# Turn work of VectorE in front of its weight residues, and rotations in single instructions

## The chip, the cores and the metric

The kernel runs on one core of a Trainium2 chip. The metric is the device time of one execution in microseconds; three runs were timed before the change.

## The reference, cut to what matters

Two different blocks follow each other, each with two layers, on 512 tokens of width 1024. Each layer normalises x, projects it with wide weights, runs attention and gated branches, and adds the result of an output projection to x. What matters here are the attention heads of both blocks: queries and keys are normalised per head and rotated before the scores.

```python
# block 1 (_mla): 8 heads, 96 wide, of which the last 32 columns are rotated
q = _rmsnorm(q, q_g)
k = _rmsnorm(k, k_g)
q = jnp.concatenate([q[..., :MLA_NOPE], _apply_rope(q[..., MLA_NOPE:], cos, sin)], axis=-1)
k = jnp.concatenate([k[..., :MLA_NOPE], _apply_rope(k[..., MLA_NOPE:], cos, sin)], axis=-1)
o = _chunk_causal_attention(q, k, v)
# block 2 (hybrid_layer): 6 + 6 heads of 64, all columns rotated, and 4 heads on a memory
qa = rope(rms_norm(to_heads(a_q, N_HEADS_MOBA), qk_g[0]))
ka = rope(rms_norm(to_heads(a_k, N_HEADS_MOBA), qk_g[1]))
qb = rope(rms_norm(to_heads(b_q, N_HEADS_DIL), qk_g[2]))
kb = rope(rms_norm(to_heads(b_k, N_HEADS_DIL), qk_g[3]))
qm = rms_norm(to_heads(m_q, N_HEADS_MEM), qk_g[4])
km = rms_norm(to_heads(m_k, N_HEADS_MEM), qk_g[5])
```

In block 1 there is also a spatial gating branch, whose layer norm of `vn` stands in the same piece of code as the head preparation.

## The kernel before

**Weights.** All projections are one long series of weight steps. A step is a strip of 128 rows of a weight matrix, 256 to 512 columns wide. SyncE loads two strips at a time into one of four slots of `raw`. ScalarE rounds a strip to `w_hi` (L1044), VectorE subtracts and stores the residue `w_lo` (L1367), and TensorE multiplies in three passes, activation high by weight high, high by low, low by high, for each of up to four PSUM banks (L699), that is 12 matmuls a step. `w_hi` and `w_lo` have a ring of four slots (`RING`), so that step s can be rounded only when TensorE has used step s - 4. A `Splitter` on ScalarE and one on VectorE do this work in order; `split.beside(group, k)` brings it to three steps ahead of step k of a group (`AHEAD`), and `split_beside` (L1016) does the same in the attention sequences, where it also evicts a group that ends in the step.

**Every engine's order is written out by hand.** An engine executes its instructions in the order in which the program issues them, and a wait stops everything behind it. Work that has no fixed place is a Python generator; each `next` on it issues the instructions up to its next `yield`, here called a turn.

**Head preparation.** `head_norm` (L1411) sums squares that ScalarE has computed (one tile a turn; ScalarE keeps two tiles of squares), `inverse_roots` (L1434) finds the inverse roots in 12 small instructions in one turn, and then each tile is multiplied, one a turn. `rotate` (L1452) makes four small tables in one turn, does four products in two turns (L1466) and a subtraction and an addition in one (L1470, L1471).

**Block 1.** `prepare` holds statistics and layer norm of `vn`, the head norms of q and k, gain products (L1688) and rotations, and ends with `heads_done` (L1474), for which TensorE waits before it transposes heads (L754). `alongside` (L1478) deals it out beside the groups `u` and `za`, eight weight steps each, two turns after each residue; then `zb` takes three turns a step, and before its step 5 the rest is drained.

**Attention.** A `Stream` (L508) lists the steps: each handles up to two key tiles of one block of 128 queries of one pair of heads. Block 1 has 24 steps, block 2 has 44. TensorE, in each: transposes or scores that begin (L754, L766), then filler, which is (weight step, bank) pieces of the following projections, and then the transposes of the probabilities (L783), for which VectorE must have scaled them (L1534). ScalarE rounds weights, takes exponentials (L1091), evicts the transposes (L1105) and only then does `after_step`, with the squares of two tiles. VectorE first does what begins (copies qT and kT L1502 and L1506, scores with mask L1522, scaling), then residues and evictions, then `extra(n)`. In block 1 `extra` is `beside_ya`, with work in steps 0 to 4. In block 2 it is `beside_steps`: two turns of `b_heads`, two of `m_heads` once `mq` has ended (step 11), and the gating of outputs. In block 2 the group `bv` ends in step 6 and `mq` in step 11; VectorE evicts both (L1407), and the next group's first pieces are in the same step and need the banks.

Of the kernel before, what the change touches and what calls it, by code (L numbers as in the profile page):

```python
# [151 lines left out]
def hybrid_kernel(nc, w, out, stack):  # L152
# [26 lines left out]
    def at(name, shape, dt, offset):  # L179
        return nc.alloc_sbuf_tensor_at(name, shape, dt, offset=offset)  # L180
# [65 lines left out]
    za = at("za", [P, 4, T], F32, Y + 32 * KB)  # L246
# [3 lines left out]
    u = at("u", [P, 4, T], F32, A)  # L250
# [175 lines left out]
    def gi_of(*key):  # L426
        return gindex[key]
# [54 lines left out]
    def flat_2(name):  # L482

        return mq_flat if name == "mq" else kinds[name][:, :, :, :].rearrange("p t h d -> p t (h d)")
# [531 lines left out]
    def split_beside(split, a, n, evict_beside):  # L1016

        for gi in a.side[n][1]:
            split.to(first_step[gi] + groups[gi].K)
            if evict_beside:  # L1020
                evict_beside(gi)
        done = [s for part, _ in a.side[:n + 1] for s, _ in part]
        if done:
            split.to(done[-1] + 1 + AHEAD)
# [325 lines left out]
    def _(dve):  # L1350
# [3 lines left out]
        def mark(ins):  # L1354
            ins.then_inc(vector_done, 1)
            marks[0] += 1

        def settle():

            dve.wait_ge(vector_done, marks[0])  # L1360
# [39 lines left out]
        def evict(gi, dst):  # L1400
            split.through(gi)
            evict_now(gi, dst)
# [49 lines left out]
        def rotate(tile, d0, half, gain, cos, sin, table, tmp):  # L1452


            heads = tile.shape[2]
            x1, x2 = tile[:, :, :, d0:d0 + half], tile[:, :, :, d0 + half:d0 + 2 * half]
            g1 = gain[:, d0:d0 + half].unsqueeze(1).to_broadcast([P, NT, half])
            g2 = gain[:, d0 + half:d0 + 2 * half].unsqueeze(1).to_broadcast([P, NT, half])
            settle()
            for i, (trig, g) in enumerate(((cos, g1), (sin, g2), (sin, g1), (cos, g2))):  # L1460
                mark(dve.tensor_tensor(table[:, i, :, :], trig, g, ALU.mult))
            settle()
            yield
            for i, xx in enumerate((x1, x2, x1, x2)):
                t4 = table[:, i, :, :].unsqueeze(2).to_broadcast([P, NT, heads, half])
                mark(dve.tensor_tensor(tmp[i][:, :, :, :], xx, t4, ALU.mult))  # L1466
                if i % 2:
                    yield
            settle()
            mark(dve.tensor_tensor(x1, tmp[0][:, :, :, :], tmp[1][:, :, :, :], ALU.subtract))  # L1470
            mark(dve.tensor_tensor(x2, tmp[2][:, :, :, :], tmp[3][:, :, :, :], ALU.add))  # L1471
            yield

# [4 lines left out]
        def alongside(work, gis, per_step, at_end=None, drain=True):  # L1478

            for gi in gis:  # L1480
                for kk in range(groups[gi].K):
                    split.beside(gi, kk)
                    for _ in range(per_step):
                        next(work, None)
                if at_end:
                    at_end(gi)
            if drain:
                for _ in work:
                    pass

        def begin(a, what, *of):
            if what == "turn":
                turned(a, *of)
            elif what == "scores":
                scores(a, *of)
            else:
                scaled(a, *of)
# [42 lines left out]
        def evicted_out(a, g, evict_out):  # L1540
            evict_out(g, aux_wait_full(dve, a.key("O", g)), read_of(a.key("O", g)))

        def attention(a, evict_out, evict_beside, extra, drain=None):

            for n, (m, _, _) in enumerate(a.steps):
                for event in a.begin[n] + a.middle.get(n, []):
                    if drain and event[0] == "turn":
                        drain(event[1])
                    begin(a, *event)
                split_beside(split, a, n, evict_beside)  # L1550
                extra(n)
                g = m // NT
                if g and n == a.first_step_of(g):
                    evicted_out(a, g - 1, evict_out)
# [34 lines left out]
        def block_1(l):  # L1589
# [109 lines left out]

            a = attention_1(l)  # L1700
            work = prepare()
            alongside(work, [gi_of(1, l, n) for n in ("u", "za")], 2, at_end, False)

            def sum_out(g):
                key = (1, l, "sv", g)
# [223 lines left out]
        def block_2(l):  # L1929
            split.through(gi_of(2, l, "aq"))  # L1930
            evict(gi_of(2, l, "ak"), lambda b: flat_2("ak")[:, b, :])

            def kind_heads(a, gain):
                qq, kk = kinds[a + "q"], kinds[a + "k"]
                yield from head_norm([tile[:, t, :, :] for tile in (qq, kk) for t in range(NT)])
                for tile, g in ((qq, gain), (kk, gain + 1)):
                    yield from rotate(tile, 0, HD // 2, gain_2[:, l, g, :], cos2[:, :, :], sin2[:, :, :],
                                      table_2, rope_2)
                heads_done()

            def memory_heads():
                tiles = ([mq_tok[:, t, :, :] for t in range(NT)] + [mkv[:, t, 0, :, :] for t in range(NMEM // P)])
                yield from head_norm(tiles)
                settle()
                for n, tile in enumerate(tiles):
                    g = gain_2[:, l, 4 if n < NT else 5, :].unsqueeze(1).to_broadcast([P, EH, HD])
                    mark(dve.tensor_tensor(tile, tile, g, ALU.mult))
                    yield
                heads_done()

            def beside_2(gi):
                evict_now(gi, lambda b: flat_2(group_key[gi][2])[:, b, :])

            def at_end(gi):
                if gi == gi_of(2, l, "bq"):
                    evict_now(gi, lambda b: flat_2("bq")[:, b, :])

            a = attention_2(l)
            gate_at, _, lo_at = y2_plan(a)

            def gate_name(kk):
                return ("ag", "bg", "mg")[kk // 3]

            def out_2(g, bank, read):

                if g < 5:
                    dve.tensor_copy(y2_place(g), bank[:, :]).then_inc(read, 1)
                else:
                    wait_gemm_read(dve, gi_of(2, l, gate_name(g)), g % 3)
                    dve.tensor_tensor(y2_place(g), bank[:, :], gates_T[gate_name(g)][:, g % 3, :], ALU.mult)\  # L1970
                       .then_inc(read, 1)

            def gate_y2(kk):
                wait_gemm_read(dve, gi_of(2, l, gate_name(kk)), kk % 3)
                aux_wait_read(dve, a.key("O", kk))
                dve.tensor_tensor(y2_place(kk), y2_place(kk), gates_T[gate_name(kk)][:, kk % 3, :], ALU.mult)\
                   .then_inc(y2_ready, 1)

            def part_y2(kk):
                dve.wait_ge(y2_hi_ready, KD * l + kk + 1)  # L1980
                hi, lo = y2_parts(kk)
                dve.tensor_tensor(lo, y2_place(kk), hi.bitcast(F32), ALU.subtract).then_inc(y2_lo_ready, 1)

            dve.wait_ge(keys_zeroed, 1)
            a_heads, b_heads, m_heads = kind_heads("a", 0), kind_heads("b", 2), memory_heads()
            alongside(a_heads, [gi_of(2, l, n) for n in ("av", "bq")], 2, at_end)
            for kk in range(KD):
                for event in a.lead.get(kk, []):
                    begin(a, *event)
                split.beside(gi_of(2, l, "bk"), kk)  # L1990

            def drain(g):
                for _ in b_heads if g == FIRST_B else m_heads if g == FIRST_M else ():
                    pass

            n_m = a.step_that_ends(2, l, "mq")

            def beside_steps(n):
                for work in [b_heads] + [m_heads] * (n > n_m):
                    next(work, None)  # L2000
                    next(work, None)
                if n in gate_at:
                    gate_y2(gate_at[n])
                if n in lo_at:
                    part_y2(lo_at[n])

            def evict_tokens(gi):
                if group_key[gi][2] in ("bv", "mq"):
                    beside_2(gi)

            attention(a, out_2, evict_tokens, beside_steps, drain)
            evicted_out(a, 7, out_2)
            part_y2(7)
            tail(2, l)
# [119 lines left out]
```

## Time and profile before

| | us |
|---|---|
| three timed runs | 1673.45, 1673.48, 1674.01 (median 1673.48) |
| profiled execution | 1672.92 |
| its span | 1671.1 |
| TensorE matmuls busy | 1601.1 (96%) |
| weight loads of TensorE | 1317.0 (79%) |
| VectorE busy | 993.0 (59%) |
| ScalarE busy | 730.1 (44%) |
| GpSimd busy | 48.1 (3%) |

In the profile, times are microseconds from the span's start. PE is TensorE's matmuls, PEld its weight loads, DVE is VectorE, ACT is ScalarE, POOL is GpSimd; L1367 is a line of the kernel. Busy time of matmuls is modelled at the end of each, and they overlap. A wait is put down to whatever released it last.

### The profile page before, as it was taken

What the parts mean: (1) busy time and instruction counts of PE and PEld (TensorE: products, weight loads), DVE (VectorE), ACT (ScalarE), POOL (GpSimd) and SP (SyncE); (2) the same over time, 40 slices, a digit from 0 to 9 for tenths busy, and PEclk for the clock granted to TensorE, in tenths of its full rate; (3) what the DMA queues carried; (4) which work ended last, traced back from release to release, by engine and by line L of the source; (5) the groups of instructions that cost most, each with busy time, mean ns of one, the idle gap of its engine ahead of it and who ended that gap; (6) DMA issues with size and microseconds to landing.
All of it is one profiled execution on the core that took longest, in us unless ns stands there. A gap on an engine that the chain in (4) does not pass through costs nothing.

```text
span 1671.1 us, 21692 instructions
## 1 busy us (share of the span) xinstructions
PE 1601.1 (96%) x8121; PEld 1317.0 (79%) x8121; DVE 993.0 (59%) x2214; ACT 730.1 (44%) x1503; POOL 48.1 (3%) x76
## 2 busy tenths in 40 slices
PE   6999999999999999999999999999989999998999
PEld 6887778788887887777788887998766789975677
DVE  4597655444344488756443445487876555688663
ACT  4444444333233443543433334435456554344662
POOL 0000001000001000001000001000000010000000
PEclk9999999999999999999999999999999999999999
DMA  7332122333333332112333232331112223211121
GB/s 221 88 88 75 51 64 64 101 89 89 102 98 95 93 90 76 51 51 77 88 89 101 89 126 82 104 86 54 57 29 73 91 87 95 79 51 42 35 76 63
DMA packets 80884, 136.24 MB, mean 82 GB/s; under 512 B 8190, under 2 KB 33420, under 8 KB 80780
## 3 DMA queue, kind: packets, MB, share of 16 engines
q1 hardware_dynamic: 77264, 129.48, 26.0%
q10 hardware_dynamic: 3516, 5.37, 1.0%
q8 instruction: 65, 1.06, 0.3%
q14 instruction: 39, 0.32, 0.1%
HBM read 132.74 MB, written 2.10 MB: 81 GB/s over the span
## 4 chain that ended last, share of the span: by engine, by line
PE 75%; DVE 17%; ACT 5%; issue 2%; DMA 0%; ACTq 0%; POOL 0%; DVEq 0%
PE gemm_bank L699 61%; PE aux_bank L766 4%; PE aux_bank L795 3%; DVE w_lo L1367 3%; PE aux_bank L783 3%; DVE rope L1466 2%; ACT w_hi L1044 1%; PE aux_bank L754 1%; DVE head_sums L1419 1%; DVE probs L1522 1%; ACT probs L1091 1%; DVE kT L1506 1%; DVE probs L1534 1%; PE aux_bank L671 1%; PE aux_bank L730 1%
## 5 line engine op out<-in xcount | busy, mean ns | idle before, releaser
L1044 ACT ACTIVATE w_hi<-raw 128x512 fp32r<-128x512 f32 (+3 forms) x524 | 305.6, 587 | 669.6 <-PE gemm_bank L699 668.2
L1367 DVE TENSOR_TENSOR w_lo<-raw,w_hi 128x512 fp32r<-128x512 f32 (+3 forms) x524 | 330.3, 636 | 442.6 <-ACT w_hi L1044 441.0
L699 PE MATMUL gemm_bank<-act_hi,w_hi 128*128 128x512 f32 x768 | 316.5, 412 | 7.9 <-DVE mq_flat L1407 3.8
L699 PE MATMUL gemm_bank<-act_hi,w_lo 128*128 128x512 f32 x768 | 300.4, 391 | 0.0
L699 PE MATMUL gemm_bank<-act_lo,w_hi 128*128 128x512 f32 x768 | 299.8, 390 | 0.0
L699 PE MATMUL gemm_bank<-w_hi,act_hi 128*128 128x384 f32 (+3 forms) x736 | 269.6, 366 | 6.1 <-DVE bq L1407 2.9
L699 PE MATMUL gemm_bank<-w_lo,act_hi 128*128 128x384 f32 (+3 forms) x736 | 257.6, 350 | 0.0
L699 PE MATMUL gemm_bank<-w_hi,act_lo 128*128 128x384 f32 (+3 forms) x736 | 257.4, 350 | 0.0
L699 PEld LDWEIGHTS gemm_bank<-act_hi,w_hi 128*128 128x128 f32 x768 | 144.7, 188 | 43.8 <-issue 11.2
L699 PEld LDWEIGHTS gemm_bank<-act_lo,w_hi 128*128 128x128 f32 x768 | 144.8, 189 | 31.8 <-issue 2.9
L699 PEld LDWEIGHTS gemm_bank<-act_hi,w_lo 128*128 128x128 f32 x768 | 144.4, 188 | 31.0
L699 PEld LDWEIGHTS gemm_bank<-w_hi,act_hi 128*128 128x128 f32 x736 | 139.4, 189 | 23.9 <-issue 9.7
L699 PEld LDWEIGHTS gemm_bank<-w_lo,act_hi 128*128 128x128 f32 x736 | 139.4, 189 | 11.3 <-issue 1.9
L699 PEld LDWEIGHTS gemm_bank<-w_hi,act_lo 128*128 128x128 f32 x736 | 139.1, 189 | 9.7
L766 PE MATMUL aux_bank<-kT,qT 128*128 128x256 f32 (+7 forms) x384 | 121.6, 435 | 5.9 <-DVE kT L1506 4.8
L1105 ACT ACTIVATE probsT<-aux_bank 128x256 f32<-128x256 f32 (+1 forms) x136 | 71.8, 528 | 114.3 <-PE aux_bank L783 113.5
L1091 ACT ACTIVATE probs<-probs,neg_max 128x128 f32<-128x128 f32 (+2 forms) x192 | 104.2, 544 | 35.6 <-DVE neg_max L1522 35.2
L783 PE MATMUL aux_bank<-ident,probs 128*128 128x128 f32 x464 | 75.7, 279 | 14.4 <-DVE probs L1534 14.2
L766 PEld LDWEIGHTS aux_bank<-kT,qT 128*128 128x128 f32 (+1 forms) x384 | 64.2, 193 | 27.5 <-DVE kT L1506 9.2
L783 PEld LDWEIGHTS aux_bank<-ident,probs 128*128 128x128 f32 x464 | 56.3, 141 | 37.0 <-DVE probs L1534 21.0
L699 PE MATMUL gemm_bank<-y_hi,w_hi 128*128 128x512 f32 x192 | 74.8, 390 | 0.3 <-ACT gate L1225 0.3
L699 PE MATMUL gemm_bank<-y_hi,w_lo 128*128 128x512 f32 x192 | 74.7, 389 | 0.0
(287 smaller groups left out, 2087.9 us busy)
## 6 DMA issues: line engine op xcount, KB each, us to landing
raw<-in_w_in SPq DMA_DIRECT2D x104, 512.0 KB, 3.6
raw<-in_w_in SPq DMA_DIRECT2D x64, 384.0 KB, 3.3
raw<-in_w_out SPq DMA_DIRECT2D x32, 512.0 KB, 3.7
raw<-in_w_branch SPq DMA_DIRECT2D x24, 512.0 KB, 3.7
raw<-in_w_mem_kv SPq DMA_DIRECT2D x8, 512.0 KB, 3.6
raw<-in_w_in SPq DMA_DIRECT2D x16, 256.0 KB, 2.8
raw<-in_w_in SPq DMA_DIRECT2D x8, 416.0 KB, 4.7
x<-in_x SPq DMA_DIRECT2D x4, 512.0 KB, 5.2
```

Source lines behind the costliest of these rows:

```text
L671: last = pe.transpose(bank[0:rows, t * P:(t + 1) * P], source(t, kk), ident[:, :])
L699: last = pe.matmul(o, a, c, start=begin and n == 0, stop=end and n == 2)
L730: last = pe.transpose(bank[:, t * P:(t + 1) * P], source[:, t, kk * P:(kk + 1) * P], ident[:, :])
L754: last = pe.transpose(bank[0:kind.rows, t * P:(t + 1) * P], of(h, t), ident[:, :])
L766: pe.matmul(bank[:, 0:n_keys * P], a.qT_of(g, x)[:, i * P:(i + 1) * P], a.kT_of(g, x)[:, 0:n_keys * P], start=True, stop=True).then_inc(fu ...
L783: last = pe.transpose(bank[:, c:c + P], probs[a.where][m % 3][:, x, j * P:(j + 1) * P], ident[:, :])
L795: last = pe.matmul(bank[x * HD:(x + 1) * HD, kind.first_i(j) * P:T], kind.v_of(a.head(g, x), j), a.probsT_of(g, x, j), start=(j == 0), sto ...
L1044: act.activation(w_hi[:, s % RING, 0:n], raw[:, p % RAW, kk % PIECE, 0:n], ACT.Copy)\
L1091: act.activation(rows, rows, ACT.Exp, bias=neg_max[:, c:c + 1], scale=-1.0, accum_out=row_sum[:, c:c + 1]).then_inc(probs_ready, 1)
L1105: act.activation(a.turned_to(m, j0, j1), bank[:, 0:2 * (j1 - j0) * P].rearrange("p (x j s) -> p x j s", x=2, s=P), ACT.Copy)\
L1367: dve.tensor_tensor(w_lo[:, s % RING, 0:n], raw[:, p % RAW, kk % PIECE, 0:n], w_hi[:, s % RING, 0:n].bitcast(F32), ALU.subtract).then_inc( ...
L1466: mark(dve.tensor_tensor(tmp[i][:, :, :, :], xx, t4, ALU.mult))
```

## The change

Four edits, all on VectorE's instruction order; no instruction is added or removed. `rotate` yields after each of its six wide instructions instead of after each pair (seven turns instead of four). `attention` calls `extra(n)` ahead of `split_beside`, in both blocks. `prepare` is dealt out in three turns a weight step beside `u` and `za` instead of two. In block 2, `b_heads` gets two turns a step up to step 4 and four from step 5.

```diff
--- before.py
+++ after.py
@@ -1464,10 +1464,10 @@
             for i, xx in enumerate((x1, x2, x1, x2)):
                 t4 = table[:, i, :, :].unsqueeze(2).to_broadcast([P, NT, heads, half])
                 mark(dve.tensor_tensor(tmp[i][:, :, :, :], xx, t4, ALU.mult))
-                if i % 2:
-                    yield
+                yield
             settle()
             mark(dve.tensor_tensor(x1, tmp[0][:, :, :, :], tmp[1][:, :, :, :], ALU.subtract))
+            yield
             mark(dve.tensor_tensor(x2, tmp[2][:, :, :, :], tmp[3][:, :, :, :], ALU.add))
             yield
 
@@ -1547,8 +1547,8 @@
                     if drain and event[0] == "turn":
                         drain(event[1])
                     begin(a, *event)
+                extra(n)
                 split_beside(split, a, n, evict_beside)
-                extra(n)
                 g = m // NT
                 if g and n == a.first_step_of(g):
                     evicted_out(a, g - 1, evict_out)
@@ -1699,7 +1699,7 @@
 
             a = attention_1(l)
             work = prepare()
-            alongside(work, [gi_of(1, l, n) for n in ("u", "za")], 2, at_end, False)
+            alongside(work, [gi_of(1, l, n) for n in ("u", "za")], 3, at_end, False)
 
             def sum_out(g):
                 key = (1, l, "sv", g)
@@ -1996,9 +1996,11 @@
             n_m = a.step_that_ends(2, l, "mq")
 
             def beside_steps(n):
-                for work in [b_heads] + [m_heads] * (n > n_m):
-                    next(work, None)
-                    next(work, None)
+                for _ in range(2 if n < 5 else 4):
+                    next(b_heads, None)
+                if n > n_m:
+                    for _ in range(2):
+                        next(m_heads, None)
                 if n in gate_at:
                     gate_y2(gate_at[n])
                 if n in lo_at:
```

## Rows read from the trace of the kernel before

**Rows 1.** The page's first part: busy time, share of the span, instructions.

```profile
PE 1601.1 (96%) x8121; PEld 1317.0 (79%) x8121; DVE 993.0 (59%) x2214; ACT 730.1 (44%) x1503; POOL 48.1 (3%) x76
```

**Rows 2.** TensorE's waits, whole span: line <- releaser: us in total, times, longest.

```profile
PE aux_bank L783 <- DVE probs L1534: 14.2, 12, 2.0
...
PE gemm_bank L699 <- DVE w_lo L1367: 4.7, 8, 1.1
PE gemm_bank L699 <- DVE mq_flat L1407: 3.8, 2, 2.7
...
PE aux_bank L754 <- DVEq L1476: 3.2, 2, 1.6
```

**Rows 3.** Windows of 40 us: length, busy of each engine, clock, DMA share, GB/s.

```profile
80.00:120.00 40.00, 39.77 (x176) 32.58 (x174) 37.44 (x72) 17.14 (x27) 1.21 (x2) 1.00 0.28 79
```

**Rows 4.** Timeline of TensorE in block 1: start, duration, work [idle before <- releaser].

```profile
78.67 0.48 PE L699 MATMUL gemm_bank<-act_hi,w_hi 128*128 128x512 f32 x1
...
120.08 0.50 PE L699 MATMUL gemm_bank<-act_hi,w_hi 128*128 128x512 f32 x1 [0.31 <-DVE w_lo L1367]
...
139.34 0.64 PE L754 MATMUL aux_bank<-ident,q 128*96 128x128 f32 x4 [1.61 <-DVEq L1476]
```

**Rows 5.** Timeline of VectorE beside u and za, first layer.

```profile
88.63 0.95 DVE L1419 TENSOR_REDUCE head_sums<-sq 128x8 f32<-128x768 f32 x1 [0.93 <-ACT sq L1064]
...
91.35 0.95 DVE L1419 TENSOR_REDUCE head_sums<-sq 128x8 f32<-128x768 f32 x1 [0.30 <-ACT sq L1064]
...
98.26 0.19 DVE L1438 TENSOR_SCALAR head_sums<-head_sums 128x64 f32<-128x64 f32 x1
...
101.28 0.96 DVE L1430 TENSOR_TENSOR q<-q,head_rstd 128x768 f32<-128x768 f32 x1
102.15 0.68 DVE L1367 TENSOR_TENSOR w_lo<-raw,w_hi 128x512 fp32r<-128x512 f32 x1
102.75 1.82 DVE L1430 TENSOR_TENSOR q<-q,head_rstd 128x768 f32<-128x768 f32 x2
...
111.24 1.92 DVE L1669 TENSOR_SCALAR vn<-vn,mean_var,rstd 128x512 f32<-128x512 f32 x4
113.19 2.50 DVE L1674 TENSOR_TENSOR vn<-vn,ln_g 128x512 f32<-128x512 f32 x4
```

**Rows 6.** Timelines: a square on ScalarE, and a residue of VectorE, block 1.

```profile
95.93 0.83 ACT L1064 ACTIVATE sq<-k 128x768 f32<-128x768 f32 x1
...
169.28 0.69 DVE L1367 TENSOR_TENSOR w_lo<-raw,w_hi 128x512 fp32r<-128x512 f32 x1 [0.60 <-ACT w_hi L1044]
```

**Rows 7.** Timeline of VectorE in block 2's attention, first layer.

```profile
1146.32 1.01 DVE L1419 TENSOR_REDUCE head_sums<-sq 128x6 f32<-128x384 f32 x2 [1.32 <-ACT sq L1064]
...
1166.46 1.02 DVE L1430 TENSOR_TENSOR bq<-bq,head_rstd 128x384 f32<-128x384 f32 x2
...
1168.94 1.94 DVE L1407 COPY bv<-gemm_bank 128x384 f32<-128x384 f32 x4
...
1183.48 3.56 DVE L1466 TENSOR_TENSOR rope<-bq,table 128x768 f32<-128x768 f32 x4
...
1212.09 0.74 DVE L1419 TENSOR_REDUCE head_sums<-sq 128x4 f32<-128x256 f32 x2 [1.29 <-ACT sq L1064]
```

**Rows 8.** Timeline of TensorE in the attention of both blocks, first layers.

```profile
172.23 0.66 PE L783 MATMUL aux_bank<-ident,probs 128*128 128x128 f32 x4 [0.99 <-DVE probs L1534]
...
1169.64 0.36 PE L699 MATMUL gemm_bank<-w_hi,act_hi 128*128 128x256 f32 x1 [0.81 <-DVE bv L1407]
...
1188.09 0.71 PE L783 MATMUL aux_bank<-ident,probs 128*128 128x128 f32 x4 [1.84 <-DVE probs L1534]
```

**Rows 9.** Windows of 2 us after that wait; the clock follows POOL.

```profile
1188.00:1190.00 2.00, 1.91 (x9) 1.64 (x9) 2.00 (x8) 1.36 (x5) 0.00 (x0) 0.64 0.03 2
1190.00:1192.00 2.00, 2.00 (x10) 1.91 (x9) 1.97 (x6) 0.00 (x0) 0.00 (x0) 0.51 0.56 194
```

## What the change is expected to do

> **What bounds the kernel now.** I read the busy times first: TensorE is busy 96% of the span and VectorE 59% [rows 1]. TensorE is the bound, so a change on VectorE counts only where TensorE waits for VectorE, now or after it. The waits of TensorE come next [rows 2]: 14.2 us for normalised probabilities, 4.7 for weight residues (w_lo), 3.8 for the eviction of `mq`, 3.2 for the end of the head preparation. These are what the edits can win. Then I looked for where VectorE has no room: in 80 to 120 us, the `u` and `za` projections, it is busy 37.4 of 40 us [rows 3]. The average of 59% hides this. The 2 us windows show four clock drops, at 528, 1188, 1508 and 1536 us; in one the granted clock is near 0.5 (1.2 GHz of 2.4) for some 3 us, right after TensorE waited 1.84 us [rows 8, 9].
>
> **Edit 1, three turns per weight step beside `u` and `za` (L1702), with rotations cut finer.** TensorE starts `u` at 78.67; from there to the 16th step (120.08, with 0.31 of wait) a weight step takes 2.72 us [rows 4]. Before turn work of step k, VectorE subtracts the residue of step k+3, so turn work of one step delays the residue of k+4, which TensorE wants 4 steps after its start. Advances from one instruction to the next [rows 5]: a residue 0.60, a normalising product 0.87 and a head sum, as long, the same; the inverse roots 3.02 (98.26 to 101.28); the layer norm 1.95, then 2.5 twice; a gain product, as wide as a residue, 0.6. With two turns a head step costs 0.60 + 2 x 0.87 = 2.34, under 2.72; with three 3.21, over it. The same generator is then laid out in threes:
> - u0 ends with the first head sum, 87.0. u1: residue, three sums; these wait for ScalarE's squares as they do now (idle 0.93, 0.30) and the third ends at 92.2. Residue 5 comes at 92.8, wanted at 92.27: TensorE waits 0.7.
> - u2: three sums, 95.8; residue 6 at 96.4, wanted 95.7: waits 0.9.
> - u3: the eighth sum needs ScalarE, which first rounds step 9 and for that needs step 5 used; the rounding (some 0.5) plus the square of 0.83 take 1.3 us [rows 6], so the sum ends about 98.4. Roots 3.0, first product 0.9, residue 7 at 102.9, wanted 99.3: waits 3.7.
> - u4, u5: residue + three products (3.2 each) against 2.72: waits 0.5 and 0.5. u6: one product, an empty turn, the first norm pass, residue 10 at 112.75: waits 0.7.
> - u7: both other norm passes and a gain product, 5.6, then residue 11 at 118.95, wanted 115.6: waits 3.5. TensorE starts step 11 at 119.1.
> - From za1 on a turn is 0.6, three are 1.8 plus 0.6: under 2.72. VectorE gains ground, no more waits, and the heads are done near 136, during za7, not at 139.
>
> TensorE reaches the first turn of a head pair after step 20: 119.1 + 10 x 2.72 = 146.3. Now it gets there at 139.34, its waits of 0.31, 0.7 and 1.61 (and small gaps) included [rows 2, 4]. So 10.5 us of waits replace 3.5: **+7.0 us** a layer, +14.0 for two (the second layer's times repeat the first's, 511.6 us later). Adding no DMA, the edit moves none past another; the weight loads wait for residues, which come later, and four raw slots keep them ahead. If VectorE were much idler than this row of 80 to 120 says, the edit would cost 0, and it could win at most the 3.5 us a layer that TensorE waits here now; if every turn waited for squares as in u1, up to 2 us more per layer.
>
> **The clock after the long waits.** The wait of 1.84 us was followed by a drop, others of 1.6 us [rows 4] and 1.9 us were not; the new ones of 3.5 to 3.7 us are longer than all of these. A drop loses 0.36 x 2 + 0.49 x 2 = 1.7 us [rows 9]. After the wait at step 7 VectorE is the limit anyway and swallows it; after step 11 TensorE is: +1.7 a layer, **+3.4** (bounds 0 and +10 for six new drops; -5 if the three old ones in block 2 go and none comes). The Trainium skill, "TensorE: Matmul & The Clock Gate", Part 1, states that the halved clock is the default of an idle array and that work releases it. By a drop after each wait above 3 us, half hidden, the sum holds; by no drops it would be 3.4 lower. The trace agrees that a drop follows a wait, but not after every wait.
>
> **Edit 2, `extra(n)` ahead of the residues.** In block 1 it touches steps 0 to 4. At 169.3 VectorE idles 0.6 before a residue [rows 6] and TensorE waits 1.0 soon after for probabilities [rows 8]; the products now fill that idle time: **-0.6** a layer, -1.2 (bounds -2 and +1). In block 2 it is the other way round in the steps whose extra work needs ScalarE's squares of the same step: steps 0, 2, 12 and 14 now idle 1.32, 1.40, 1.01 and 1.29 with the residues already behind them (first and last of the four in [rows 7]). After the change the residues stand behind this wait and the next scale and turn behind the residues. Residues of 384 columns advance 0.47: 0.94 (two) at step 0, 0.5, 0.5 and 0.5 at the others, and TensorE waits for the following probabilities or kT at each: **+2.4** a layer.
>
> **Edit 3, four turns of `b_heads` from step 5.** Step 5 has two more products (0.93), step 6 three products and the tables (2.3), and all stand now ahead of the eviction of `bv`, which starts at 1168.94 with TensorE already waiting 0.81 [rows 7, 8]. **+3.2.** From step 7 the four turns are ropes of 0.87 each, 3.5 a step as step 9 has now [rows 7], but three steps in a row. By then TensorE is 4.6 late. VectorE: block output 1178.2, scale 1179.0, ropes and residues 1183.2, scale and scores 1185.3, step 8 1189.2, step 9 1193.5, scale 1194.4. TensorE wants these probabilities at 1186.25 + 4.6 = 1190.85 and waits 3.6, not 1.84 [rows 8]: **+1.8**. After that the rotations are over and `mq` is evicted at once: **-1.1** in the first layer, -2.7 in the second (3.8 in two waits, the longest 2.7) [rows 2]. Sum 6.3 and 4.7: **+11.0**. Bounds: -4 (all four waits gone, no new one) and +16 (each layer 8).
>
> **Edit 4, the finer cut beside `av` and `bq`** (two turns kept): 31 turns fit in 32, the last addition ends 0.1 us before the eviction of `bq` starts now; residues come a bit earlier: -0.3 in all (bounds -1 and +1).
>
> **Sum against the profiled execution:** 1672.92 (span 1671.1 and 1.8 around it) + 14.0 + 3.4 - 1.2 + 11.0 - 0.3 = 1699.8. The median shown is 0.6 above that execution, so **1700 us**.
>
> **Rivals.**
> - *A: only the preparation in block 1 hurts.* In block 2 the work merely moves within a stretch in which VectorE is nearly full, and what waits earlier isn't waited for later. For it: TensorE's waits after 1188 fall on the same engine. Against: the idle time before the head sums is lost, not moved. 1673.5 + 14 + 3.4 - 1.5 = 1689.
> - *B: only block 2 hurts*; the lead of three residues covers the preparation. Against: 3.21 over 2.72 and a root block of 3.0 use it up. 1673.5 + 11 - 1.5 = 1683.
> - *C: faster.* One mechanism: VectorE's idle time ahead of residues and evictions takes up the extra work, so its 3.5 us rope blocks no longer stand ahead of the scaling. The waits of 1.84 and 1.0 twice each, 1.1 and 2.7 for `mq`, 1.6 twice for the heads go: about -12, 1661. It decides if residues stay a full step ahead of TensorE in u3 and u7; the layout says they are 3.7 and 3.5 us late.
> - *D: worse.* As forecast, but each of four more long waits brings a drop that isn't hidden (6.8), and every turn of head sums waits for its square (4): 1711.
>
> **How the numbers follow.** Forecast 0.55, A 0.19, B 0.08, C 0.06, D 0.10, nothing moves 0.02. A measurement of this kernel can tell 0.2% (3.3 us). The range reaches below A (1689, less the 4 us of its own doubt) to 1685, leaving B and C out, and up to D: 1710. Faster 0.06, same 0.02, slower 0.92.
>
> **What would show it.** In the changed profile, TensorE's waits for w_lo rise from 4.7 to some 20 us, with two of 3 us or more per layer, before steps 7 and 11; the wait for the end of the heads is gone; the turn of the first pair starts near 146. In block 2 the wait for `bv` rises from 0.8 to about 4 a layer, that for `mq` goes, that before the tenth step's transposes doubles. Were w_lo still near 5 us, the first edit's term would be wrong; were the `bv` wait unchanged, the third's.

## The result, and the profile after

Four executions of the changed kernel took 1703.29 to 1705.31 us, median **1704.48**; the kernel before took 1673.57 beside it. The ratio is 1.0183, with an interval of 1.0170 to 1.0195: the change costs 30.9 us. The profiled execution took 1704.26, its span 1702.5. The forecast was 1700, the range 1685 to 1710. One execution of a later kernel, the one with the residues first in the steps that wait for squares, took 2025.23 at a mean granted clock of 0.751, where its three others have 0.984 to 0.986, and is left out of that kernel's numbers.

The page's first part after the change:

```profile
PE 1616.4 (95%) x8121; PEld 1328.0 (78%) x8121; DVE 993.5 (58%) x2214; ACT 730.0 (43%) x1503; POOL 48.6 (3%) x76
```

Against [rows 1] no engine has more instructions, and VectorE is busy for as long as before. TensorE's busy time grew by 15.3 us for the same matmuls. With no matmul added, that goes with a lower clock: the mean granted clock of the four executions is 0.984 to 0.986, that of the kernel before was 0.996 (the windows are below); the other 16 us are idle time. Where they lie is seen in TensorE's waits over the whole span (line <- releaser: us in total, times, longest):

```profile
PE gemm_bank L699 <- DVE w_lo L1367: 21.5, 14, 3.8
PE aux_bank L783 <- DVE probs L1534: 12.3, 10, 2.0
...
PE gemm_bank L699 <- DVE bv L1407: 8.4, 2, 4.2
...
PE gemm_bank L699 <- DVE bq L1407: 3.9, 2, 2.0
```

Beside [rows 2]: residues 4.7 to 21.5, probabilities 14.2 to 12.3. The waits for `mq` (3.8) and for the end of the heads (3.2) are gone. The wait for `bv`, 0.81 in the first layer before [rows 8], is 8.4 in two. The 40 us window that answers to [rows 3], TensorE first, its clock after POOL:

```profile
80.00:120.00 40.00, 32.41 (x130) 25.04 (x130) 36.11 (x68) 15.10 (x23) 1.21 (x2) 0.95 0.20 54
```

TensorE was busy for 39.77 of these 40 us; now it is for 32.41, with 46 matmuls fewer. VectorE is as full as before. It did not get slower, it does other things first. TensorE's timeline there, as in [rows 4] (start, duration, work, [idle before <- releaser]):

```profile
92.38 0.50 PE L699 MATMUL gemm_bank<-act_hi,w_hi 128*128 128x512 f32 x1 [0.38 <-DVE w_lo L1367]
...
95.96 0.50 PE L699 MATMUL gemm_bank<-act_hi,w_hi 128*128 128x512 f32 x1 [0.54 <-DVE w_lo L1367]
...
102.54 0.79 PE L699 MATMUL gemm_bank<-act_hi,w_hi 128*128 128x512 f32 x1 [3.56 <-DVE w_lo L1367]
...
118.52 0.50 PE L699 MATMUL gemm_bank<-act_hi,w_hi 128*128 128x512 f32 x1 [3.10 <-DVE w_lo L1367]
...
147.78 0.60 PE L754 MATMUL aux_bank<-ident,q 128*96 128x128 f32 x4
```

And VectorE's beside it, where [rows 5] had one or two products between residues:

```profile
96.91 0.95 DVE L1419 TENSOR_REDUCE head_sums<-sq 128x8 f32<-128x768 f32 x1 [1.01 <-ACT sq L1064]
...
100.92 0.96 DVE L1430 TENSOR_TENSOR q<-q,head_rstd 128x768 f32<-128x768 f32 x1
101.80 0.69 DVE L1367 TENSOR_TENSOR w_lo<-raw,w_hi 128x512 fp32r<-128x512 f32 x1
...
112.24 2.49 DVE L1674 TENSOR_TENSOR vn<-vn,ln_g 128x512 f32<-128x512 f32 x4
114.76 2.49 DVE L1678 TENSOR_TENSOR vn<-vn,ln_b 128x512 f32<-128x512 f32 x4
117.18 0.68 DVE L1688 TENSOR_TENSOR q<-q,gain_q 128x512 f32<-128x512 f32 x1
117.78 0.68 DVE L1367 TENSOR_TENSOR w_lo<-raw,w_hi 128x512 fp32r<-128x512 f32 x1
```

Both long waits read straight off this. A sum that must wait 1.01 for ScalarE, the inverse roots and a product stand ahead of the residue at 101.80, and TensorE starts 0.05 us after it ends. Two norm passes and a gain product, 5.6 us of one turn triple, stand ahead of the residue at 117.78. The chain of waits says the same: it leaves TensorE during `u` for VectorE (start, us, what):

```profile
85.88 0.69 PE gemm_bank L699 x3
...
92.38 3.05 PE gemm_bank L699 x12
...
101.80 0.69 DVE w_lo L1367
...
112.32 2.42 DVE vn L1674 x4
...
117.86 0.61 DVE w_lo L1367
...
118.52 1.50 PE gemm_bank L699 x4
```

From 95.5 to 118.5 it has no matmul. In block 2, VectorE (the first layer, beside [rows 7]):

```profile
1161.61 1.01 DVE L1419 TENSOR_REDUCE head_sums<-sq 128x6 f32<-128x384 f32 x2 [4.02 <-ACT sq L1064]
1162.53 1.02 DVE L1367 TENSOR_TENSOR w_lo<-raw,w_hi 128x384 fp32r<-128x384 f32 x2
...
1186.57 1.49 DVE L1430 TENSOR_TENSOR bk<-bk,head_rstd 128x384 f32<-128x384 f32 x3
...
1189.02 1.95 DVE L1407 COPY bv<-gemm_bank 128x384 f32<-128x384 f32 x4
...
1206.81 2.69 DVE L1466 TENSOR_TENSOR rope<-bk,table 128x768 f32<-128x768 f32 x3
1209.53 0.96 DVE L1469 TENSOR_TENSOR bk<-rope,rope 128x768 f32<-128x768 f32 x1
1210.40 0.89 DVE L1367 TENSOR_TENSOR w_lo<-raw,w_hi 128x256 fp32r<-128x256 f32 x2
```

The squares' wait was 1.32 with the residues behind it; it is 4.02 now and stands in front of two residues. `bv` is evicted after the products, and the residues at 1210.40 come after four rotation instructions. TensorE beside them, as in [rows 8]:

```profile
1189.73 0.55 PE L699 MATMUL gemm_bank<-w_hi,act_hi 128*128 128x256 f32 x1 [4.18 <-DVE bv L1407]
...
1210.88 0.39 PE L699 MATMUL gemm_bank<-w_hi,act_hi 128*128 128x256 f32 x1 [2.24 <-DVE w_lo L1367]
...
1212.34 1.12 PE L783 MATMUL aux_bank<-ident,probs 128*128 128x128 f32 x4 [0.83 <-DVE probs L1534]
```

Windows of 2 us behind these waits (granted clock after POOL), as in [rows 9]:

```profile
1188.00:1190.00 2.00, 0.27 (x1) 0.30 (x2) 1.93 (x8) 0.00 (x0) 0.00 (x0) 0.50 0.00 0
1190.00:1192.00 2.00, 2.00 (x8) 1.35 (x9) 1.30 (x4) 0.00 (x0) 0.00 (x0) 0.50 0.00 0
...
1212.00:1214.00 2.00, 1.66 (x6) 1.58 (x7) 1.96 (x7) 1.40 (x5) 0.00 (x0) 0.50 0.54 189
1214.00:1216.00 2.00, 2.00 (x8) 1.73 (x8) 1.78 (x8) 0.09 (x1) 0.00 (x0) 0.50 0.24 39
```

**A ledger.** I laid the two traces side by side at marks that both have (the first transposes or the first value product of a pair) and took by how much each comes later than before. "Clock lost" is (1 - clock) x 2 us summed over the 2 us windows below full; part of it falls under waits, and the last few us of the span are left out.

| stretch | forecast | layer 1 | layer 2 |
|---|---|---|---|
| preparation, up to the first heads of block 1 | +8.7 | +9.0 | +9.5 |
| attention of block 1 | -0.6 | -0.9 | -1.0 |
| block 2, first heads to second turn | +0.9 | +0.9 | +0.8 |
| up to value product 0 (`bv`, a square) | +3.7 | +4.5 | +4.5 |
| value product 0 to 1 | +0.7 / -0.9 | +3.4 | +0.7 |
| the rest | +0.9 | +1.5 | -0.2 |

The layers add 18.4 and 14.3, places without an edit -1.2, in all 31.4, the difference of the spans. Clock lost is 27.3 us in 11 drops, 6.8 in four before.

### The profile page after: what moved, and what is told of

The parts are those of the page before. It is cut to its first block, busy times and chain, and to the rows that moved or that the text cites. A ratio compares the mean times of both kernels' runs of the same rounds, so it can differ in the third digit from the quotient of the medians.

```text
span 1702.5 us, 21690 instructions
## 1 busy us (share of the span) xinstructions
PE 1616.4 (95%) x8121; PEld 1328.0 (78%) x8121; DVE 993.5 (58%) x2214; ACT 730.0 (43%) x1503; POOL 48.6 (3%) x76
## 4 chain that ended last, share of the span: by engine, by line
PE 76%; DVE 16%; ACT 5%; issue 2%; DMA 0%; ACTq 0%; POOL 0%; DVEq 0%
PE gemm_bank L699 62%; PE aux_bank L766 4%; PE aux_bank L795 3%; DVE w_lo L1367 3%; PE aux_bank L783 2%; DVE rope L1466 2%; DVE head_sums L1419 1%; ACT w_hi L1044 1%; DVE probs L1522 1%; ACT probs L1091 1%; DVE probs L1534 1%; PE aux_bank L754 1%; DVE kT L1506 1%; PE aux_bank L730 1%; PE aux_bank L671 1%
## 5 line engine op out<-in xcount | busy, mean ns | idle before, releaser
L699 PE MATMUL gemm_bank<-act_hi,w_hi 128*128 128x512 f32 x768 | 321.5, 419 | 16.7 <-DVE w_lo L1367 14.4
L699 PE MATMUL gemm_bank<-act_lo,w_hi 128*128 128x512 f32 x768 | 303.5, 395 | 0.0
L783 PE MATMUL aux_bank<-ident,probs 128*128 128x128 f32 x464 | 75.8, 279 | 12.4 <-DVE probs L1534 12.3
```

The source lines that it names most:

```text
L699: last = pe.matmul(o, a, c, start=begin and n == 0, stop=end and n == 2)
L783: last = pe.transpose(bank[:, c:c + P], probs[a.where][m % 3][:, x, j * P:(j + 1) * P], ident[:, :])
```

## The experiments

Each states its edit against the kernel before (b) or the changed one (c). "Shift" is the ledger's quantity.

**The parts alone.** Edit 1 with its cut in block 1 only (b):

```diff
-                if i % 2:
+                if i % 2 or d0:          # d0 > 0 only in block 1
                     yield
...
-            alongside(work, [gi_of(1, l, n) for n in ("u", "za")], 2, at_end, False)
+            alongside(work, [gi_of(1, l, n) for n in ("u", "za")], 3, at_end, False)
```

> The kernel before with edit 1 alone: three turns a weight step beside u and za and the finer rotation in block 1 only; order, b_heads and block 2's rotation as before. My theory (residues late behind three turns, plus the clock drop after): the shifts read in the changed profile at the first turn of heads, 9.0 and 9.4 us, both of this edit: 1673.5 + 18.4 = 1692. Rival (the shift needs the new order of the attention too, or comes from clock drops elsewhere): under 1683. TensorE's waits for w_lo in block 1 some 14 us.

Measured 1689.33, ratio 1.0085 [1.0070, 1.0101], +15.0. Waits for w_lo 18.2 in 12, the longest 3.8; the first heads come 7.5 and 9.5 us later. Half of the whole loss is this edit. Of the 2.7 us less than expected 1.5 are in the first layer, where the clock drop of the changed kernel at 118 is missing.

Edit 2 alone (b), the line `extra(n)` above `split_beside(...)` in both blocks:

> The kernel before with edit 2 alone: extra(n) ahead of residues and evictions in both attentions. Theory: -0.95 a layer in block 1; in block 2 +2.4 a layer for the four steps that wait for squares, +0.9 for two products ahead of bv, +3.5 for four rope products ahead of mq, one more clock drop of 1.7 in each: 1673.5 - 1.9 + 13.6 + 3.4 = 1688. Rival (the order only moves work and the time before the squares' wait is not lost): 1671 to 1674.

Measured 1678.64, 1.0023 [1.0014, 1.0032], +4.3, under a third of the 14.5 expected. The waits that it adds came where they were expected: `bv` has 3.4 us in two (1.6 before), and the greatest single wait is for `mq`, which with two turns a step is evicted behind a block of four ropes. What the expectation left out are waits that go: those for scaled probabilities are 7.8 us against 14.2, and the 1.84 ahead of the tenth step's transposes is gone in both layers. TensorE's waits for them, and its wait in block 2:

```profile
PE aux_bank L783 <- DVE probs L1534: 7.8, 8, 1.5
...
1193.75 0.77 PE L699 MATMUL gemm_bank<-act_hi,w_hi 128*128 128x512 f32 x1 [6.02 <-DVE mq_flat L1407]
```

Edit 3 alone (b), with the fine cut in block 2:

```diff
-                for work in [b_heads] + [m_heads] * (n > n_m):
-                    next(work, None)
-                    next(work, None)
+                for _ in range(2 if n < 5 else 4):
+                    next(b_heads, None)
+                if n > n_m:
+                    for _ in range(2):
+                        next(m_heads, None)
```

> The kernel before with edit 3 alone: finer rotation in block 2 only (a_heads too) and four turns of b_heads from step 5; residues and evictions first, as before. Theory: bv's eviction later by two products, 0.9; scaling for steps 8 and 10 later by rope products, +3; mq's wait gone, -1.1 and -2.7: +2 to +3 a layer, 1678. Rival (rotations done early free the later steps and nothing else is touched): the waits of 1.84 and 1.07 go, 1667.

Measured 1680.72, 1.0036 [1.0022, 1.0050], +6.4. The wait for `mq` is gone, the `bv` wait is 1.75 instead of 0.81, and the ropes delay one scaling. TensorE, block 2:

```profile
1193.96 1.12 PE L783 MATMUL aux_bank<-ident,probs 128*128 128x128 f32 x4 [4.44 <-DVE probs L1536]
```

The three parts sum to 25.7 of 30.9. Some 3 of the missing 5 us are at `bv`: it waits 1.7 with edit 2 and 1.75 with edit 3, so 2.65 would be the sum of both on 0.81, and 4.2 comes with both, in each layer. Where the other 2 are was not placed; the clock lost grew by 15.3 in the three together and by 20.5 in the changed kernel.

Edit 2 in block 1 alone (b):

```diff
-                split_beside(split, a, n, evict_beside)
-                extra(n)
+                if a.block == 1:
+                    extra(n)
+                split_beside(split, a, n, evict_beside)
+                if a.block != 1:
+                    extra(n)
```

> The kernel before with edit 2 in block 1's attention only (steps 0 to 4 have extra work there). Theory: the idle 0.6 us ahead of a residue is filled and the wait of 1.0 us for probabilities shrinks; the changed profile shows -0.93 and -0.98 us there: 1671.6. Rival (that shift came only from the lead VectorE had after edit 1): 1673.5.

Measured 1670.09, 0.9972 [0.9962, 0.9983], -4.2. Here the edit is a gain. VectorE at the place of [rows 6]:

```profile
168.22 0.68 DVE L1742 TENSOR_TENSOR u<-u,za 128x512 f32<-128x512 f32 x1
168.82 0.68 DVE L1746 TENSOR_TENSOR y_lo<-u,y_hi 128x512 fp32r<-128x512 f32 x1
169.42 0.68 DVE L1367 TENSOR_TENSOR w_lo<-raw,w_hi 128x512 fp32r<-128x512 f32 x1
```

The residue waited 0.60 for ScalarE; a product and a subtraction that don't wait for this residue now run in that time, and TensorE's wait of 0.99 before the transposes is no longer there. The ledger gives -0.93 and -0.90, 1.8 of the 2.0 us between the spans of the two traces (1669.1 and 1671.1). The rest of the -4.2 was not placed. The clock would fit: this kernel's executions have a mean granted clock of 0.995 to 0.998, those of the kernel before, timed beside it, 0.994 to 0.996.

**Parts of edit 1, and its undoing.** Three turns beside `u` only, then beside `za` only, both with rotations cut as before (b):

```diff
-            alongside(work, [gi_of(1, l, n) for n in ("u", "za")], 2, at_end, False)
+            for tag, per_step in (("u", 3), ("za", 2)):      # the other kernel: 2 and 3
+                alongside(work, [gi_of(1, l, tag)], per_step, at_end, False)
```

> The kernel before with three turns beside u and two beside za, rotation not cut finer. Theory: edit 1's price is made of the head sums, roots and norm passes that three turns put ahead of the residues of steps 5, 6, 7 and 11, all of it beside u, and the finer cut has no part: as edit 1 alone, 1689. Rival (part of it comes from za or from the cut): under 1684.

Measured 1689.57, 1.0092 [1.0079, 1.0106]; shifts +7.5 and +9.5, waits for w_lo 18.2, 12, 3.8: edit 1 alone again. So three turns beside `u` are enough for all of its cost; the fine cut and the third turn beside `za` add nothing to it once `u` has three.

> The kernel before with two turns beside u and three beside za, rotation not cut finer. Theory, laid out as before: the norm passes pair up ahead of residues 13 and 14 (1.8 and 1.5 us late), two rope pairs and a subtraction ahead of 16 (1.2), the product u * za ahead of 19 (2.8), 7.2 us against 3.5 now: +3.7 a layer, 1681. Rival (beside za the turns are short, no cost, heads done earlier): 1670 to 1673.

Measured 1685.65, 1.0071 [1.0050, 1.0091], with shifts of +6.5 and +6.7, 4.7 us more than expected. TensorE, `za` of the first layer:

```profile
114.85 0.50 PE L699 MATMUL gemm_bank<-act_hi,w_hi 128*128 128x512 f32 x1 [1.54 <-DVE w_lo L1367]
...
119.07 0.50 PE L699 MATMUL gemm_bank<-act_hi,w_hi 128*128 128x512 f32 x1 [1.16 <-DVE w_lo L1367]
...
126.01 0.50 PE L699 MATMUL gemm_bank<-act_hi,w_hi 128*128 128x512 f32 x1 [1.20 <-DVE w_lo L1367]
...
137.66 0.50 PE L699 MATMUL gemm_bank<-act_hi,w_hi 128*128 128x512 f32 x1 [3.03 <-DVE w_lo L1367]
```

All four waits came at nearly the size expected (1.8, 1.5, 1.2 and 2.8), the last behind the product of u and za (four instructions, 2.5 us at 134.50). What was not in the expectation is a clock drop of 1.7 us behind it, in each layer (138 to 144 and 656 to 662); the expectation also set 3.5 us against them for the waits that go, where the trace of the kernel before has 2.6. In the changed kernel, where VectorE has a lead on TensorE, the same product at 135.85 brings no wait.

Two turns again in the changed kernel (c, the `3` of `alongside` back to `2`):

> The changed kernel with two turns a weight step beside u and za again; finer rotation, new order and b_heads as changed. Theory: edit 1's cost lies in the third turn, not in the finer cut, so all of 15 (edit 1 alone, timed) to 18.4 (its shifts) goes: 1686 to 1689. Rival (the cut itself costs, by more turns left for zb): above 1693.

Measured 1690.47, 1.0103 [1.0089, 1.0117], 14.0 below the changed kernel: the third turn costs about as much with the other edits present. The heads come 7.9 and 8.2 us earlier, still 1.2 and 1.3 later than in the kernel before, because they now end too late. TensorE, block 1:

```profile
139.81 1.08 PE L754 MATMUL aux_bank<-ident,q 128*96 128x128 f32 x4 [3.81 <-DVEq L1476]
```

The wait was 1.61 before [rows 4]. The fine cut makes three more turns of each rotation, and with two a step more of them are left for the end. A turn count and a cut belong together.

**Undoing edit 2 by place in block 2.** Residues and evictions first only in the steps in which `bv` or `mq` ends (c):

```diff
-                extra(n)
-                split_beside(split, a, n, evict_beside)
+                late = a.block == 2 and any(group_key[gi][2] in ("bv", "mq") for gi in a.side[n][1])
+                if not late:
+                    extra(n)
+                split_beside(split, a, n, evict_beside)
+                if late:
+                    extra(n)
```

> The changed kernel, but in the two steps of block 2 in which VectorE evicts bv and mq the residues and evictions come ahead of extra(n) again. Theory: the wait of 4.2 us for bv falls to 1.7 (the two products of step 5 remain), 2.5 a layer, and the clock drop after it goes or halves (1.7 to 3.4 us): 1704.5 - 5 - 3 = 1696. Rival (VectorE is full there, so what isn't waited for at bv is waited for at step 10's probabilities): 1703 to 1705.

Measured 1692.47, 1.0116 [1.0103, 1.0130], 12.0 below the changed kernel, 3.5 more than expected. TensorE at this eviction:

```profile
1188.22 0.35 PE L699 MATMUL gemm_bank<-w_hi,act_hi 128*128 128x256 f32 x1 [1.72 <-DVE bv L1407]
```

4.18 became 1.72, as with edit 3 alone. The waits for `bv` account for 5 us (8.4 to 3.4). In block 2 the clock loses 8.5 us against 15.3, and the drop of 3.4 behind the eviction (1186 to 1196) is gone. The two profiled executions are 9.1 us apart, so some 4 of 9 are not these waits; that they are clock fits the windows, and no run changes the clock alone.

Residues first in the steps that wait for squares (c; `a.block == 1 or n not in (0, 1, 2, 3, 4, 12, 13, 14)` as the condition for `extra` first):

> The changed kernel, but in steps 0 to 4 and 12 to 14 of block 2, whose extra work waits for ScalarE's squares, the residues come first again. Theory: the +0.9, +0.5, +0.5 and +0.5 a layer go: 1704.5 - 4.8 = 1699.7. Rival (those shifts come from clock drops or are given back later): 1703 or more.

Measured 1701.75, the middle of three, 1.0165 [1.0150, 1.0181], 2.7 below the changed kernel; that interval overlaps the changed kernel's, so the times alone don't settle it. The profiled executions are 5.0 apart (1699.30). The wait for squares fell back from 4.02 to 1.32, and TensorE's first instruction after each of the four steps came earlier by 0.94, 0.44, 0.46 and 0.45 in the first layer and 0.94, 0.47, 0.47 and 0.47 in the second. The mechanism has just the size of the residues that were moved, 4.6 us by the ledger. The rest of the trace gives and takes: drops go in one place and come in another (at 18 and 1458, where the changed kernel has none).

**Built from what helped.** Fine cut everywhere, two turns beside `u` and `za`; `extra` first in block 1 and in steps 7 to 10 and from 15 of block 2; the product of u and za moved beside `zb` (b, cut to its core):

```diff
-                split_beside(split, a, n, evict_beside)
-                extra(n)
+                first = a.block == 1 or 7 <= n <= 10 or n >= 15
+                if first:
+                    extra(n)
+                split_beside(split, a, n, evict_beside)
+                if not first:
+                    extra(n)
...
+                for _ in range({7: 4, 8: 3, 9: 3, 12: 3}.get(n, 2)):
+                    next(b_heads, None)
```

> A version made of what the runs favour, on the kernel before: finer rotation everywhere, two turns beside u and za, extra(n) first in block 1, in steps 7 to 10 and from 15 on in block 2, b_heads turns 2 but 4 in step 7 and 3 in steps 8, 9 and 12, and the product u * za moved from the end of za to step 5 of zb, where VectorE idles 2.95 us. Theory: block 1's order -1.9 (timed alone -4.2 with its drops), the moved product takes 2.5 us from ahead of the heads' end and with it most of the waits of 0.7 and 1.6 us, -2.3 a layer, the smaller rope blocks -1 a layer: 1673.8 - 1.9 - 4.6 - 2 = 1665. Rival (TensorE's waits there only change place): 1670, as with the order alone.

Measured 1664.62, 0.9945 [0.9932, 0.9959]. It gains, with 2.90 us of new wait at the first turn of `bq` in each layer:

```profile
PE aux_bank L754 <- DVEq L1476: 8.6, 4, 2.9
```

To take that wait away the late third turn was pulled ahead (`{7: 4, 8: 3, 9: 3, 10: 3}`):

> The combined version with another deal of b_heads: 4 turns in step 7, 3 in steps 8, 9 and 10, 2 in 11 and 12. Theory: in the combined version the heads of block 2 came late (TensorE waited 2.9 us a layer for their end, the shift at that place was +3.0), because three turns stood in step 12; with them done a step earlier that wait goes, some of it back at step 11: 1664.6 - 3 = 1661.5. Rival (VectorE is full there and the wait only moves to the eviction of mq): 1664 to 1665.

Measured 1674.12, 1.0003 [0.9995, 1.0012]: a miss by 12.6. The wait stayed at 2.90, and clock lost was 15.4 instead of 3.4. Both kernels had issued the last addition by step 12. What TensorE waits for is not that addition but `heads_done` (L1474), which a generator issues only when it is called **once more** after its last `yield`. In both that call fell in step 13. The last kernel puts it in step 12 (`{7: 4, 8: 3, 9: 3, 11: 3, 12: 3}`), against the first combined one one call more, in step 11, so that one rotation instruction moves a step ahead too:

> The combined version with three turns of b_heads in steps 11 and 12 (4 in step 7, 3 in 8 and 9, 2 elsewhere), so that the generator's last call, which signals that the heads are done, falls in step 12 itself. In both earlier combined versions the last addition was issued in step 12 but the signal only in step 13's drain, behind the wait for ScalarE's squares: TensorE waited 2.9 us for it in each layer. Theory: this wait goes (5.8 us) and nothing else moves by more than 1 us a layer: 1664.6 - 5.8 = 1659. Rival (the second deal's loss came from VectorE being full, and the wait moves elsewhere): 1664 or more.

Measured **1661.51**, 0.9924 [0.9910, 0.9937]: 12.3 us faster than the kernel before, 43 faster than the changed one. TensorE's waits of this kernel:

```profile
PE aux_bank L783 <- DVE probs L1534: 9.7, 8, 2.0
...
PE aux_bank L754 <- DVEq L1476: 2.7, 2, 1.4
```

For the heads 8.6 in four waits fell to 2.7 in two. The first turn of `bq` comes 3.1 and 3.0 us earlier than with the call in step 13, and 1.4 of each is given back at the next pair. VectorE ends the last addition of the first layer at the same time in both (1195.3), but TensorE starts on the heads at 1196.26 here and at 1199.04 there, so the wait was for the call. The kernel gains 3.1 us by the medians, not the 5.8 that were expected; the executions of the two overlap, and the two profiled ones are equal within 0.4 us, with 6.8 us of clock lost here and 3.4 there.

## Why the prediction was right, and where a size was off

The forecast of 1700 was 4.5 us low. The main waits came in the places forecast; the sizes differ, some in opposite directions. Step by step:

- **Edit 1, +7.0 a layer and +1.7 of clock.** Measured +9.0 and +9.5. Waits forecast 0.7, 0.9, 3.7 and 3.5 came as 0.38, 0.54, 3.56 and 3.10 in the first layer and 0.66, 0.31, 3.80 and 2.00 in the second, before the steps named. The head preparation ended at 135.3, forecast 136. The three waits of 0.5 to 0.7 between the long ones came in neither layer: the drop behind the first long wait slowed TensorE to VectorE's pace. So the total was nearer than its parts. Waits grew by 4.9 and 4.3 us a layer, not 7.0, and the other 4.1 and 5.2 stand beside lower clock (3.4 and 5.1 lost), forecast 1.7. The two errors cancel because VectorE sets when step 11 starts (118.5, forecast 119.1), whether TensorE waits or runs slowly until then. Taking the third turn out (-14.0) and putting it in alone (+15.0) gave about the same size.
- **Edit 2 in block 1, -0.6 a layer.** Measured -0.9 and -1.0; alone it makes the kernel faster by 0.28%, more than the order's 1.8 us in the traces. The term was too small: it counted the 0.6 us of idle time before a residue, and the whole wait of 0.99 went.
- **Edit 2 at the squares, +2.4 a layer.** Undoing it moved the marks by 2.3 and 2.35.
- **Edit 3.** The wait for `bv` was forecast at some 4 and came as 4.18 and 4.17. For the tenth step 3.6 was forecast before the probabilities' transposes; 0.22, 2.24 and 0.83 came, 3.3 in all, and most of it stands before a matmul that wants a residue. The working had the residues behind the ropes too, but let TensorE wait only for the scaling. The wait for `mq` went as forecast.
- **Edit 4, -0.3.** The wait for `bq` went up, 2.9 to 3.9 in two waits. It lies ahead of block 2's first heads, and a wait for a residue of 0.23 and 0.27 just before it went; in the first layer the shift is +15.3 on both sides of it, so the term came out at nothing. Edit 3 alone and the combined kernels show 4.0 for `bq` too, the kernels without the fine cut in block 2 2.9, so it comes from the cut and not from the order or the turns.
- **The clock.** The term that was mis-sized. It was costed at +3.4, all in block 1, and at nothing in block 2. By the 2 us windows block 1 loses 12.0 us after and 1.7 before, and block 2 15.3 after and 5.1 before, in six drops against three. The forecast for block 2 was +10.7, the ledger has +16.1. The one stretch that exceeds it most, +3.4 against +0.7, begins with +1.5 at half clock behind the `bv` wait and holds a drop of 3.4 us of its own (1210 to 1220). Putting the evictions first took 12.0 us away with 5 us of waits. This is read from windows and from the clock of every execution; no run changes the clock alone.

Rival A (1689, only block 1 hurts) is excluded by edits 2 and 3 alone, both slower. Rival B (1683, only block 2) by edit 1 alone. Rival C, the gain from VectorE's idle time, is true in one place, block 1's attention, and is what the combined kernel is built on. Rival D (1711) is the one that counted the clock in block 2: more drops came there with the new waits, as it says, though its turns of head sums did not each wait.

The Trainium skill, "TensorE: Matmul & The Clock Gate", Part 1, says that how many slow matmuls a start costs varies between runs of one kernel. The four executions here lie 2.0 us apart; that they differ by single drops would fit, but only one of them has a trace.

## What to carry to other kernels

When side work is dealt out between an in-order producer's items, compare per item the whole work ahead of it (its own, the side work, and any wait inside it) with the time in which the consumer uses one; 3.21 against 2.72 us, with waits for squares and 3.0 us of inverse roots in one turn, had TensorE waiting from the sixth of sixteen steps on, in spite of a lead of three items. Side work gains only in front of an item that would have waited anyway, and only if it doesn't itself wait for something of the same step; evictions that free a bank go first. And look at which call issues a "done" signal: here moving that one call took away a wait of 2.9 us a layer, of which 1.4 came back at the next pair.

## What was not expected of the hardware

- The drops have sizes: 1.7 us lost, or 3.4. Each of the eleven after the change is one of these, as were the four before (1.7 each).
- A long wait is neither enough nor needed for one. The kernel before has it already: a wait of 1.95 us (at 1219) without a drop, one of 1.97 (at 1536) with one. In the second combined kernel the clock falls behind waits of 0.89 and 0.82 (at 267 and 274):

```profile
274.00:276.00 2.00, 1.92 (x10) 1.93 (x11) 0.62 (x2) 0.00 (x0) 0.00 (x0) 0.60 0.20 26
```

- Two combined kernels have the same wait of 2.90 us before the same matmul. In the first (ratio 0.9945), no drop; windows of 2 us, granted clock after POOL:

```profile
1200.00:1202.00 2.00, 2.00 (x13) 1.69 (x12) 1.94 (x4) 0.00 (x0) 0.00 (x0) 1.00 0.00 0
1202.00:1204.00 2.00, 2.00 (x7) 0.97 (x6) 1.37 (x5) 1.21 (x3) 0.00 (x0) 1.00 0.19 25
```

In the second (ratio 1.0003), 1.7 us lost:

```profile
1202.00:1204.00 2.00, 2.00 (x11) 1.74 (x11) 1.42 (x3) 0.00 (x0) 0.00 (x0) 0.71 0.00 0
1204.00:1206.00 2.00, 2.00 (x8) 1.57 (x7) 1.12 (x2) 0.00 (x0) 0.00 (x0) 0.50 0.00 0
```

- The second kernel's eleven executions lie within 1673.7 to 1676.2 and the other's five within 1662.1 to 1665.6. The two orders differ in one turn, and the waits for `mq` by 1.7 us, so some 8 of the 9.5 us stand beside the drops. The mean granted clock says the same of every execution: 0.991 to 0.993 in the slower kernel, 0.996 to 0.998 in the other. Three of the seven drops more (at 18, 274 and 1438) lie where the two kernels have the same order. What decides that stays open: a wait of 1.95 (at 1244) was followed by a drop after the change, one of 1.96 in the first combined kernel (at 1215) was not.
